# A hybrid attention and state-space decoder layer on eight cores: both k pieces multiplied with x before its norm, free buffers first, a new order of steps

### What is the reference?

```python
h = rmsnorm(x, norm1_w)                       # x * rsqrt(mean(x*x) + EPS) * norm1_w
proj = h @ w_in                               # 1024 x 9248
q, k, v, z, xbc, dt, ga, gb = split(proj)
q = rmsnorm(q per head of 64, q_norm_w)
k = rmsnorm(k per head of 64, k_norm_w)
attn = stick_breaking_attention(q, [k_past, k], [v_past, v], sb_bias)   # pages through page_table
xbc, conv_new = causal_conv([conv_state, xbc]);  xbc = silu(xbc)
y, ssm_new = ssd_chunked(xs, softplus(dt + dt_bias), -exp(a_log), B, C, ssm_state)
y = rmsnorm((y + d_skip * xs) * silu(z), ssd_norm_w)
merged = sigmoid(ga) * (attn @ w_pa) + sigmoid(gb) * (y @ w_pb)
x = x + merged @ w_out
h2 = rmsnorm(x, norm2_w)
x = x + (silu(h2 @ w_gate) * (h2 @ w_up)) @ w_down      # inner width 2816
```

### What does the change do?

Five things. (1) The first piece of weights is loaded ahead of x, and `par` on ScalarE's queue; ScalarE and VectorE split `x * norm1_w`, without the root, as each quarter of x lands; TensorE multiplies k 0 with it, with the sums of squares between the tiles, and then k 1 in full. Both k results are multiplied by the root afterwards (`k_scaled`). (2) The normed x then overwrites `x_hl`, and v 0 is interleaved with q. (3) A piece goes to a home that has held the fewest pieces, among those free; before, it went to the lowest numbered one, even when the piece ahead of it was still there. (4) The squares of the odd rows of x are made by GpSimd, ahead of its first page loads, which so wait for x. (5) SCHEDULE and LATER are new throughout: C 0 0 now comes after x 0, x 15 ahead of gb 0 0, and many stages lie elsewhere. In `cb` a wait on `mix_made` is added. The diff, with the rest of SCHEDULE and LATER left out:

```diff
 SCHEDULE = """
 k 0 0:
-q 0 0-3: k_drain 0, dt_parts, k_norm 0, q_drain
-k 1 0: k_drain 1
-v 0 0: k_norm 1, q_norm, v_drain 0
-C 0 0: v_turn 0, q_turn 0, q_turn 1, q_turn 2, conv_taps B 0, v_drain 1
-v 1 0: conv_drain B 0, v_turn 1
-B 0 0: att_score 0, att_score 1
...
+k 1 0:
+v 0 0:
+q 0 0-3: k_square 0, k_square 1, k_norm 0, dt_parts, q_drain, k_norm 1, v_drain 0, q_norm
+v 1 0: v_turn 0, q_turn 0, v_drain 1, q_turn 1, q_turn 2, conv_drain B 0
+B 0 0: conv_taps B 0, conv_silu B 0, v_turn 1, att_score 0, conv_taps x 0, att_score 1
+x 0 0:
+C 0 0: att_score 2, att_turn 0
+C 0 1: page_turn 0 0, conv_drain x 0, att_turn 1, att_pv 0, att_score 3
+x 1 0: att_pv 1, conv_drain x 1, conv_silu x 0, att_turn 2, att_score 4, att_turn 3, att_pv 2, att_score 5
+x 2 0: conv_drain x 2, conv_taps x 1, att_turn 4, att_score 6
+C 0 2:
...
 
@@ -449,6 +449,8 @@
         q_rows = after_flat[:, 0:GROUPS * CHUNK].rearrange("p (g c) -> p g c", g=GROUPS)
         early.close()
 
+        x_even = [sq[:, 0, 0:WIN], sq[:, 1, 0:WIN], after[:, 0, :], after[:, 1, :]]
+        x_odd = [keep[:, 0, :], keep[:, 1, :], conv_acc[:, 0, 0:WIN], conv_acc[:, 1, 0:WIN]]
...
         for p in range(NP):
-            h = min(range(len(homes)), key=lambda h: (home_free[h], h))
+            h = min(range(len(homes)), key=lambda h: (max(home_free[h], 0), len(home_holds[h]), h))
             home_of.append((h, len(home_holds[h])))
             home_holds[h].append(p)
             home_free[h] = split_step(FULL_PIECES.index(p)) if PIECES[p][0] in FULL else LAST_USE[p]
...
         @block.sync
         def _(sp):
-            for i in range(4):
+            def load_x(i):
                 sp.dma_start(x_in[:, 2 * i:2 * i + 2, :], x_t[:, 2 * i:2 * i + 2, :]).then_inc(sem(f"x_in{i}"), 16)
-            sp.dma_start(par[:, :], params).then_inc(sem("par_in"), 16)
+
             for p in range(NP):
                 wait_home(sp, p)
                 sp.dma_start(weight(p), weights[p]).then_inc(sem(f"home_in{home_of[p][0]}"), 16)
                 if p == 0:
+                    for i in range(KD // 2):
+                        load_x(i)
+                elif p == 5:
                     sp.dma_start(const[:, :], consts).then_inc(sem("const_in"), 16)
                     sp.dma_start(wdt[:, :, :], w_dt).then_inc(sem("wdt_in"), 16)
-                elif p == 4:
+                elif p == 8:
                     sp.dma_start(conv_old[:, :, :], conv_state).then_inc(sem("conv_old_in"), 16)
                     sp.dma_start(dt_par[:, 0:2], dt_params).then_inc(sem("dt_par_in"), 16)
             store_rows(sp, 0)
@@ -712,6 +717,9 @@
             pool.memset(conv_src[:, :, 0:HALO], 0.0).then_inc(sem("conv_zeros"), 1)
             pool.memset(x_own_t[:, :, C_M:LANES], 0.0)
             pool.memset(att[:, :, MINE:LANES], 0.0).then_inc(sem("own_padded"), 1)
+            for i in range(KD // 2):
+                pool.wait_ge(sem(f"x_in{i}"), 16)
+                pool.tensor_tensor(x_odd[i], x_in[:, 2 * i + 1, :], x_in[:, 2 * i + 1, :], ALU.mult).then_inc(sem("x_odd_squared"), 1)
...
@@ -840,14 +848,14 @@
         @block.tensor
         def _(pe):
             pe.wait_ge(sem("cols_made"), 1)
-            for i in range(KD // 2):
-                pe.wait_ge(sem("x_squared"), i + 1)
+            def x_squares(i):
+
+                pe.wait_ge(sem("x_pair_squared"), i + 1)
                 for h in range(2):
-                    mm = pe.matmul(spare(("x_ss", h))[:, 0:HALF], ones, conv_acc[:, i % 2, h * HALF:(h + 1) * HALF], start=i == 0, stop=i == KD // 2 - 1)
+                    cols = slice(h * HALF, (h + 1) * HALF)
+                    mm = pe.matmul(spare(("x_ss", h))[:, 0:HALF], ones, x_odd[i][:, cols], start=i == 0, stop=i == KD // 2 - 1)
                     if i == KD // 2 - 1:
                         mm.then_inc(is_full(("x_ss", h)), 1)
-                if i < KD // 2 - 1:
-                    mm.then_inc(sem("x_summed"), 1)
 
             def full_product(outs, w, k, start, stop):
 
@@ -932,21 +940,35 @@
                     pe.wait_ge(sem("lo_made"), f + 1)
                 if f == 0:
                     pe.wait_ge(sem("x_split"), k + 1)
+                elif f == 2:
+                    pe.wait_ge(sem("x_split"), KD + k + 1)
                 w = [half[:, f % RING, k * P:(k + 1) * P] for half in (w_hi, w_lo)]
                 mm = full_product([bank(u, h)[:, 0:HALF] for h in range(2)], w, k, k == 0, k == KD - 1)
                 if k == KD - 1:
                     mm.then_inc(sem("step_done"), 1)
+                elif f == 1:
+                    mm.then_inc(sem("x_raw_used"), 1)
 
             def full_step(s):
 
                 for k in range(KD):
                     full_tile(s, k)
 
-            def first_steps():
+            def raw_steps():
 
                 for k in range(KD):
                     full_tile(0, k)
-                    own_tile(1, k // PAIR, k % PAIR)
+                    if k % 2:
+                        x_squares(k // 2)
+                full_step(1)
+
+            def normed_steps():
+
+                full_tile(2, 0)
+                for k in range(KD):
+                    if k + 1 < KD:
+                        full_tile(2, k + 1)
+                    own_tile(3, k // PAIR, k % PAIR)
 
             def turn_lanes(out, rows):
 
@@ -1254,10 +1276,12 @@
                         y_old=y_old, y_new=y_new, new_states=new_states, y_norm=y_norm, h2_turn=h2_turn, x1_root=x1_root, open_mixer=open_mixer)
             for s, step in enumerate(STEPS):
                 if s == 0:
-                    first_steps()
-                elif step.what in FULL:
+                    raw_steps()
+                elif s == 2:
+                    normed_steps()
+                elif s > 3 and step.what in FULL:
                     full_step(s)
-                elif s > 1:
+                elif s > 3:
                     own_step(s)
                 for name, *a in stages(s, "pe"):
                     if name in work:
@@ -1288,14 +1312,29 @@
                     wait_step(act, FIRST_USE[FULL_PIECES[f - RING]])
                 act.activation(w_hi[:, f % RING], weight(p), ACT.Copy).then_inc(sem("hi_made"), 1)
 
+            def copy_window(u, dst):
+
+                wait_unit(act, u)
+                act.activation(dst[:, 0:HALF], bank(u, 0)[:, 0:HALF], ACT.Copy).then_inc(bank_free(u, 0), 1)
+                act.activation(dst[:, HALF:WIN], bank(u, 1)[:, 0:HALF], ACT.Copy).then_inc(bank_free(u, 1), 1)
+
+            act.dma_start(par[:, :], params).then_inc(sem("par_in"), 16)
             use_table("natural_log_exp_and_others")
...
             act.wait_ge(sem("cols_made"), 1)
+            def x_even_squares(i):
+                act.activation(x_even[i], x_in[:, 2 * i, :], ACT.Square).then_inc(sem("x_even_squared"), 1)
+
+            make_hi(0)
+            act.wait_ge(sem("par_in"), 16)
             for i in range(KD // 2):
                 act.wait_ge(sem(f"x_in{i}"), 16)
-                if i >= 2:
-                    act.wait_ge(sem("x_squared"), i - 1)
-                act.activation(sq[:, i % 2, 0:WIN], x_in[:, 2 * i, :], ACT.Square).then_inc(sem("x_half_squared"), 1)
-            make_hi(0)
+                if i == KD // 2 - 1:
+                    x_even_squares(i)
+                for k in (2 * i, 2 * i + 1):
+                    act.activation(x_hl[:, k, 0, :], x_in[:, k, :], ACT.Copy, scale=par[:, PAR_W1 + k:PAR_W1 + k + 1]).then_inc(sem("x_hi_made"), 1)
+                if i < KD // 2 - 1:
+                    x_even_squares(i)
+            make_hi(1)
...
+            copy_window(UNIT_OF["k", 0], k_pre[:, 0, :])
+            make_hi(2)
             for k in range(KD):
+                if k < KD - 1:
+                    act.wait_ge(sem("x_raw_used"), k + 1)
+                else:
+                    wait_step(act, 1)
                 act.wait_ge(sem("x_normed"), k + 1)
                 act.activation(x_hl[:, k, 0, :], x_in[:, k, :], ACT.Copy).then_inc(sem("x_hi_made"), 1)
-            def copy_window(u, dst):
-
-                wait_unit(act, u)
-                act.activation(dst[:, 0:HALF], bank(u, 0)[:, 0:HALF], ACT.Copy).then_inc(bank_free(u, 0), 1)
-                act.activation(dst[:, HALF:WIN], bank(u, 1)[:, 0:HALF], ACT.Copy).then_inc(bank_free(u, 1), 1)
-
-            def k_drain(j):
-                u = UNIT_OF["k", j]
-                copy_window(u, k_pre[:, j, :])
-                wait_unit_read(act, u)
+                if k == 2:
+                    copy_window(UNIT_OF["k", 1], k_pre[:, 1, :])
+
+            def k_square(j):
+                act.wait_ge(sem("k_scaled"), j + 1)
                 act.activation(sq[:, j, 0:WIN], k_pre[:, j, :], ACT.Square).then_inc(sem("k_squared"), 1)
...
             def k_norm(j):
@@ -1331,7 +1371,7 @@
                 if j:
                     act.wait_ge(sem("k_made"), j)
                 else:
-                    act.wait_ge(sem("x_normed"), KD)
+                    act.wait_ge(sem("k_scaled"), 2)
```

(130 more changed lines are left out.)

### Where does the old version spend its time?

The page is one execution under the profiler, slowest core; times in us unless marked ns, Lnnn a source line. Parts: engine busy times, 40 slices in busy tenths (PEclk is TensorE's granted clock), DMA queues, the critical chain, the costliest instruction groups (busy, mean ns, idle before and its releaser), DMA issues.

```text
span 479.3 us, 12695 instructions; the slowest of 8 cores (470.1 to 479.3 us)
## 1 busy us (share of the span) xinstructions
PE 443.7 (93%) x5511; PEld 330.2 (69%) x5511; DVE 216.7 (45%) x370; ACT 136.0 (28%) x287; POOL 85.1 (18%) x168
## 2 busy tenths in 40 slices
PE   3499779999999999999999999999999999997897
PEld 2255768888978887747879777856556587555654
DVE  3561143676798684474548774472701101011000
ACT  2420451647463457420504313121200300000000
POOL 2270000122231064020115222040420000000000
PEclk9999799999999999998999999999999999999999
DMA  7597595212413954123651382689999999999981
GB/s 193 172 289 234 160 320 198 84 46 89 133 19 121 261 179 135 44 89 102 203 159 46 108 265 74 239 237 334 300 318 330 333 336 290 344 334 331 308 298 30
DMA packets 27431, 96.85 MB, mean 202 GB/s; under 512 B 3664, under 2 KB 4240, under 8 KB 27120
## 3 DMA queue, kind: packets, MB, share of 16 engines
q1 hardware_dynamic: 25296, 89.93, 59.4%
q0 software_dynamic: 1888, 5.96, 4.1%
q10 hardware_dynamic: 192, 0.15, 0.1%
HBM read 93.41 MB, written 2.61 MB: 200 GB/s over the span
## 4 chain that ended last, share of the span: by engine, by line
PE 78%; issue 4%; ACT 1%; DVE 1%; POOL 0%; ACTq 0%; POOLq 0%; DVEq 0%
PE product_bank L913 37%; PE product_bank L856 8%; PE product_bank L857 8%; PE product_bank L859 8%; PE spare_bank L1204 2%; PE spare_bank L1225 2%; PE spare_bank L1216 1%; PE spare_bank L1027 1%; PE spare_bank L1191 1%; PE spare_bank L1046 1%; PE spare_bank L1166 1%; PE spare_bank L1034 1%; PE spare_bank L1065 1%; PE spare_bank L954 1%; PE spare_bank L1235 1%
## 5 line engine op out<-in xcount | busy, mean ns | idle before, releaser
L856 PE MATMUL product_bank<-x_hl,w_hi 128*128 128x260 f32 x384 | 106.2, 297 | 4.2 <-DVE x_hl L1653 4.1
L857 PE MATMUL product_bank<-x_hl,w_hi 128*128 128x260 f32 x384 | 101.9, 286 | 0.0
L856 PEld LDWEIGHTS product_bank<-x_hl,w_hi 128*128 128x128 f32 x384 | 73.8, 192 | 11.9 <-issue 9.9
L859 PE MATMUL product_bank<-x_hl,w_lo 128*128 128x260 f32 x384 | 78.4, 286 | 0.0
L857 PEld LDWEIGHTS product_bank<-x_hl,w_hi 128*128 128x128 f32 x384 | 73.8, 192 | 1.1 <-issue 1.0
L913 PE MATMUL product_bank<-w_raw,x_own_t 128*32 128x256 f32 (+1 forms) x1152 | 66.8, 379 | 1.1 <-issue 1.1
L859 PEld LDWEIGHTS product_bank<-x_hl,w_lo 128*128 128x128 f32 x384 | 60.2, 192 | 0.0
L1628 DVE TENSOR_TENSOR w_lo<-w_raw,w_hi 128x1024 fp32r<-128x1024 f32 x24 | 29.8, 1244 | 56.2 <-ACT w_hi L1289 56.2
L913 PEld LDWEIGHTS product_bank<-w_raw,x_own_t 128*32 128x32 f32 x1152 | 35.2, 113 | 27.5 <-issue 9.9
L1790 DVE SCALAR_TENSOR_TENSOR conv_acc<-conv_src,par,conv_acc 128x523 f32<-128x523 f32 x60 | 48.0, 800 | 2.1
L1289 ACT ACTIVATE w_hi<-w_raw 128x1024 fp32r<-128x1024 f32 x24 | 25.5, 1064 | 37.5 <-PE product_bank L859 19.8
(11 more groups left out here) (286 smaller groups left out, 706.9 us busy)
## 6 DMA issues: line engine op xcount, KB each, us to landing
w_raw<-weights SPq DMA_DIRECT2D x110, 512.0 KB, 8.3
mixer_room<-weights SPq DMA_DIRECT2D x21, 512.0 KB, 20.1
w_after<-weights SPq DMA_DIRECT2D x14, 512.0 KB, 18.2
w_in_x<-weights SPq DMA_DIRECT2D x9, 512.0 KB, 18.8
x_in<-weights SPq DMA_DIRECT2D x6, 512.0 KB, 20.3
x_in<-x_t SPq DMA_DIRECT2D x4, 520.0 KB, 7.5
conv_acc<-weights SPq DMA_DIRECT2D x3, 512.0 KB, 18.8
b_t<-weights SPq DMA_DIRECT2D x3, 512.0 KB, 19.8
```

Of the source, the lines that this page charges most:

```text
L856: pe.matmul(out, w[0], x_hl[:, k, 0, cols], start=start, stop=False)
L857: pe.matmul(out, w[0], x_hl[:, k, 1, cols], start=False, stop=False)
L859: mm = pe.matmul(out, w[1], x_hl[:, k, 0, h * HALF:(h + 1) * HALF], start=False, stop=stop)
```

### How long did it take before?

| what | us |
|---|---|
| three timed runs | 475.95, 480.37, 537.02 (median 480.37) |
| profiled execution: time, and span of its slowest core (5) | 481.07, 479.3 |
| spans of the eight cores; granted TensorE clock | 470.1 to 479.3; 0.978 to 0.993 |
| busy: PE, PEld, DVE, ACT, POOL | 443.7, 330.2, 216.7, 136.0, 85.1 |
| a matmul of L846 (sum of squares), 4 records | 2.07 |
| one tile (of 8) of a full step, from start to start: 53.70 to 55.00, and 58.57 to 59.29 | 1.30 and 0.72 |
| stages in the start: k 0 and q from 22.38 to the start of the next, L1117, 44.81; k 1 from 52.03; v 0 ends and L1009 starts at 65.74; v 1 from 73.26 | |
| SyncE held back by L1628's `w_lo`, 0 to 120 us | 83.7 in 9 waits |
| PE idle of the first matmul of a group in 420 to 480, at L913 | 4.5 in 3 waits |

### What was expected?

TensorE was taken to bound the kernel nearly everywhere but to wait in the first 79 us; head work ending at 61 instead of 79 saves some 18 us, 16 kept, middle 0: 464 us, range 456 to 473.

### Did it help?

New time over old: 0.9618, so faster.

The changed kernel takes 460.97 us, the median of 4 runs, beside 479.77 us for the kernel before on the same chips: a ratio of 0.9618 with a 95% interval of 0.9562 to 0.9675. One run of the changed kernel (526.8 us) and one of the kernel before (537.0 us) had one die at a lower granted clock; the ratios, and the medians and differences from here on, leave such runs out, which makes it 460.8 beside 479.2 us, 18.3 us less. The profiled execution took 460.83 us, its slowest core (2) 459.0 us.

The account below looks back on a forecast made before the run.

Parts of the forecast that it names:

- the head of the kernel: Work up to v 1's end: ends at 61 instead of 79 us, some 18 us less, 16 of them kept.
- v 1: After q's end at 47 and 4 us of small k sums and dt: 5.8 us, then turns, 2 us, ending near 59.
- the middle: Busy throughout and only reordered: 0 us, with 5 us either way.
- the tail: End of the kernel, DMA full, TensorE idling 2.3 of 10 us: its loads should move forward with the rest.
- The start: k 0 begins near 10 us, ends near 22 to 24; v 0 with q runs from near 29 to 47.
- moving C 0 0: C 0 0, moved back, costs 1.5 to 3 us elsewhere, taking the head's end from 59 to 61.
- the price of the buffers: At the start: second weight load leaves only at 18.48 us although eleven buffers are empty; no size given.
- 2 us that I held back for turns and page work: Head: 16 of some 18 us kept, as the new turns and the page work may wait a little.
- The rivals: DMA-paced tail from 300 us turns gain into weight waits: 477 us, or 490; 0.13 within 2%, 0.04 slower.

### Why was the prediction right, and what it had wrong?

I forecast 464 us, in 456 to 473; measured were 460.97. The sum took 18 us off the head of the kernel, the work up to the end of v 1 at 79 us, of which I kept 16, and gave nothing for the middle and the tail.

**The main cause.** TensorE stands idle less in the first 84 us. Its first product starts at 11.6 us instead of 22.4, it then runs on without a stop to 51.6, and from 44 to 84 us it idles 2.5 us instead of 8.2 (5.7 to 8.6 by core). The first attention score comes 15.9 us sooner, and the end 18.0 us (means over the cores); 1.5 of the 15.9 are the short step C 0 0, which moved behind the first score. Three parts of the change share the gain, and each was taken out of or put into a kernel:

| kernel | median (lowest to highest), us |
|---|---|
| before | 478.6 (475.9 to 483.0) |
| before, with only the new rule for buffers | 473.9 (472.4 to 477.0) |
| that, with the new head (products of x before its norm, v 0 with q) | 464.6 (464.0 to 467.0) |
| that, with the new order instead | 465.6 (464.6 to 466.8) |
| changed kernel: all three | 460.8 (460.8 to 461.1) |
| changed kernel without the new rule | 472.4 (472.4 to 474.1) |
| changed kernel with the products held back until the root | 468.7 (468.0 to 470.2) |

The rule for buffers is worth 4.7 us alone and 11.5 us within the changed kernel. With it, the head is worth 9.2 us in the old order and 4.7 in the new one, and the order 8.3 us with the old head and 3.8 with the new one. The parts overlap: the early start and the new order both take away idle time of the same 84 us. The early products are what the new head lives on: with them held back it is 3.1 us slower than the old head with the same rule and order (468.7 and 465.6). These are differences of medians, and the runs of one kernel lie up to 7 us apart, so a difference of 1 or 2 us between the parts isn't settled; that the rule is the largest single loss when taken away is. The other things that came with the new head (the first piece of weights ahead of x, `par` on ScalarE's queue, squares on GpSimd, page loads behind x) were not taken apart.

**The start: right.** I said k 0 begins near 10 us, ends at 22 to 24, v 0 and q begin near 29 and end at 47. It began at 11.6 (9.5 to 11.9 by core), the last squares of x were done at 23.3, q's first tile started at 30.6, after v 0's first two tiles, and q ended at 47.5. With TensorE held until the root, k 0 began at 24.2 and the kernel took 468.7 us, 7.9 us more.

**The middle: right.** I gave the reordered middle 0 us. Between the first score and the first product of pb the gain stands still, 15.9 and 16.1 us; in all eight kernels that were profiled this stretch takes 254.9 to 255.2 us (means over the cores). I had charged 2 us for moving C 0 0 into it, and that price did not show.

**Wrong: the price of the buffers.** I mentioned that the second load of weights left at 18.5 us with eleven buffers empty and gave it no term of its own; the sum took the weights of k 1, v 0 and q as landed in time, which holds only with the new rule. Before the experiments I expected the rule to be worth within 1 us in the kernel before and 2 to 7 us within the changed one. It was 4.7 and 11.5. The step that failed was to read the 3.7 us before k's squares as ScalarE's own time. ScalarE was standing for a piece of weights that had to wait for the buffer of the piece it had just split: it waited 5.48 us for a load that left at 43.91. With the rule alone changed, this wait is gone on all eight cores. In the changed kernel without the rule, four pieces in a row go through one buffer, five loads need 21 us to leave, the DMA is 15% busy from 15 to 30 us instead of 94%, and q waits 3.8 and 4.4 us (slowest core). With the new rule for the first 12 of 166 pieces alone the kernel took 461.6 us, so it is these loads and no later ones.

**Mis-sized: v 1.** I had v 1 run straight on after the small sums and end near 57. It waited 2.3 us at 53.9, for ScalarE's copies of v 0 out of the banks that v 1 needs, and its first two tiles ran at 1.30 us each, in a granted clock of 0.50, the lower of the two levels (1.2 GHz instead of 2.4); the turns behind it came at 61.1 and ended at 62.7, where I had put 59. ScalarE's timeline in the changed kernel shows why the copies are late:

```profile
50.15 0.79 ACT L1519 ACTIVATE dt_part<-spare_bank 128x260 f32<-128x260 f32 x2
50.83 0.87 ACT L1391 ACTIVATE after<-product_bank 128x512 f32<-128x512 f32 x2
51.66 0.85 ACT L1367 ACTIVATE sq<-spare_bank,eps_col 128x260 f32<-128x260 f32 x2
52.58 0.64 ACT L1375 ACTIVATE rinv<-sq 128x520 f32<-128x520 f32 x1
53.12 0.37 ACT L1318 ACTIVATE keep<-product_bank 128x260 f32<-128x260 f32 x1
```

v 0 has been done since about 45 us; its copy stands behind the parts of dt, q's copy and the second norm of k.

**Luck in the number.** v 1 and the turns came 3.7 us later than I had them. That 464 was still 3 us too high is owed to items of the other sign: 2 us that I held back for turns and page work (the turns waited 0.2 us), 2 us charged for C 0 0, and 2 us won in the tail.

**Not foreseen: 2 us in the tail.** From the first product of pb to that of down the kernel before takes 100.6 us and the changed one 98.5; TensorE idles 4.9 and 4.0 us of it (means over the cores). The five kernels with the new order take 98.5 to 99.3 us there, the three with the old one 99.6 to 100.8. That points to the order, but single cores take from 96 to 104 us, no run isolates it, and the cause stays open.

**The rivals.** I feared that the tail, paced by its full DMA, would turn the gain of the head into waits for weights. It did not: what is won at the start arrives whole at the end. In the DMA rows of the two pages the digits stay at 9 from the 28th slice on before (324 us) and from the 27th on after (298 us): the full stretch of the DMA moved forward as well.

### What carries over to other kernels?

When the waits name an engine that works in order, look at what that engine was waiting for before it: here "squares of k, 3.7 us" was a load that had no buffer, and spreading the first loads over the empty buffers took it away. A rule that picks buffers by the time at which a schedule calls them free should prefer one that was never used. Starting products before a normalisation, with the scale applied to the result, fills the time in which the input lands. Here the first product started 12.6 us earlier by it, and the kernel was 7.9 us faster, as products paced by the landing of x take longer. It pays only if the weights for the next steps are on the chip by then; without them 11.5 of the 18 us were lost again. And when an early stage is moved, check the order of the engine that empties its result: the 2.3 us before v 1 come from a copy that was ready to run for 8 us.

### What did the runs show of the hardware that was not expected?

A stop of TensorE can cost more than its length, but the same stop does not always. In the changed kernel with the old rule for buffers, behind waits of 3.8 and 4.4 us, 24 and 48 matmuls took 2.40 and 4.48 us instead of 1.50 and 2.80, at a granted clock of 0.60 and 0.61. In the changed kernel all eight cores wait the same 2.3 us before v 1. On the slowest core (2) the next two tiles took 1.30 us each, and then 0.72; on cores 1, 4 and 7 all tiles took 0.72 to 0.80 us from the first on. From 53.9 to 56.6 us, core 2 and then core 1 (granted clock third from the right, 0.50 and 1.00):

```profile
53.90:56.60 2.70, 2.70 (x12) 2.70 (x13) 1.56 (x3) 1.12 (x3) 1.28 (x3) 0.50 0.99 335
53.90:56.60 2.70, 2.69 (x22) 2.70 (x23) 1.56 (x3) 1.17 (x3) 1.28 (x3) 1.00 0.98 308
```

What decides between the two is not shown. The Trainium skill, "TensorE: Matmul & The Clock Gate", section "What's actually happening", says that the low clock is the default state and that activity lifts it; the rows of core 2 agree, where the full pace came back while TensorE was at work.

The granted clock of the page did not always show this. In the kernel before, the 24 matmuls at 25.14 us took 2.79 us, against 1.50 from 29.37 on, in stretches whose granted clock reads 1.00; in the changed kernel the first two tiles of k 0 (11.6 to 14.5 us) ran at half the pace of those from 16.9 on, in a stretch that also reads 1.00. The same page of the Trainium skill, section "Seeing it yourself", warns that the recorded clock events can be unreliable on trn2; here the spacing of the matmuls was the surer sign.
